# Fourteen earlier chunks as seven pairs of seven products, instead of two projected plainly and six pairs

### What does this kernel compute?

```python
h = rms_norm(x, g_pre)                       # x: 2048 tokens x 1024
proj = jnp.einsum('bsd,dc->bsc', h, w_in)    # rq, rk, rv, rg, aq, ak, av, ag
kv = jnp.einsum('bnjhd,hj,bnjhe->bnhde', kc, zeta, vc)      # per 128-token chunk
def step(state, kv_c):
    return chunk_decay[None, :, None, None] * state + kv_c, state
_, prev = lax.scan(step, jnp.zeros((bsz, nh, dk, dv), f32), jnp.moveaxis(kv, 1, 0))
cross = jnp.einsum('bnihd,hi,bnhde->bnihe', qc, xi, prev)   # the state of all earlier chunks
o = inner + cross                            # then group norm and SiLU gate
# beside it: sliding-window attention; both halves gated, projected, normed, added to x
```

### Which lines change?

The two plainly projected chunks become a seventh pair. Their projections, the loads and splits of their inputs, and the evacuations `keep_k` and `keep_v` go. TensorE goes from the last own unit right to P1 and P2 of the first pair, then P5. The weight sums are made earlier, between the splits of the weights: the raw tiles of the sums are loaded in among the weight blocks, the first one among those of the own queries (block 4), into two alternating homes. The first scaling of each raw tile (`t_gain`) and the copies of the turned blocks (`keep_turned`) go from VectorE to ScalarE. Row loads for the norms of later chunks move behind.

```diff
-PLAIN = 2
-PAIRS = (EARLY - PLAIN) // 2
+PAIRS = EARLY // 2
...
-PRODUCTS = [("P1", 0)]
+PRODUCTS = [("P1", 0), ("P2", 0)]
 for _s in range(PAIRS):
-    PRODUCTS += [("P5", _s), ("P6", _s), ("P2", _s), ("P7", _s)]
+    PRODUCTS += [("P5", _s), ("P6", _s)] + ([("P2", _s)] if _s else []) + [("P7", _s)]
...
-PIECES += [("w", b, p) for b in range(4, len(BLOCKS)) for p in range(W_PIECES)]
-PIECES += [("x", 3), ("n", 3), ("h", 2), ("n", 4), ("n", 5)]
+PIECES += [("w", b, p) for b in range(4, len(BLOCKS)) for p in range(W_PIECES)] + [("n", 3)]
...
-        t_pair = [flat(kv_sb[:, 1, :, :]) if j == 2 else kept_pair for j in range(HALF_KT)]
-        t_late = [s1_sb[:, :] if j == 2 else kept_late for j in range(HALF_KT)]
-        t_k = [kept_pair[:, 0:SEC], kept_pair[:, SEC:DM], kept_late, kept_pair[:, 0:SEC]]
+        t_pair = [(kept_pair, flat(k_t[:, :, :]))[j % 2] for j in range(HALF_KT)]
+        t_late = [(kept_late, s1_sb[:, :])[j % 2] for j in range(HALF_KT)]
+        t_k = [kept_pair[:, 0:SEC], kept_pair[:, SEC:DM], kept_late, v_sb[:, 0, :]]
...
                 if PIECES[n] == ("w", 4, 1):
+                    load_t(0)
+                if PIECES[n] == ("w", 4, 3):
                     sp.dma_start(cst[:, C_CAUSAL:], consts[:, C_CAUSAL:]).then_inc(const_in, 16)
                     sp.dma_start(sink[:, :], sinks.partition_broadcast(P)).then_inc(const_in, 16)
-                if PIECES[n] == ("w", 4, 3):
-                    load_t(0)
-                if PIECES[n] == ("w", 6, 3):
                     load_t(1)
-            load_rows(6)
+                if PIECES[n] == ("w", 6, 0):
+                    load_t(2)
+            load_t(3)
             load_a1(0)
             load_a2(0)
+            load_rows(4)
+            load_t4(3)
+            load_b1(0)
+            load_b2(0)
             for j in range(3):
                 load_t4(j)
...
             own_unit(6, 0)
+            spread_rho(0)
             own_unit(6, 1)
-            plain("v", 0)
             turn(7)
-            plain("v", 1)
+            product(nth_product("P1", 0) - 1)
+            product(nth_product("P2", 0) - 1)
             turn(8)
-            plain("k", 0)
-            spread_rho(0)
-            plain("k", 1)
-            plain_state(0)
-            product(0)
...
+            def t_gain(j):
+                v1 = t_pair[j][:, SEC:DM]
+                act.wait_ge(t_pair_in[j], 16)
+                nc.scalar.activation(v1, v1, ACT.Copy, scale=gain[:, j:j + 1]).then_inc(t_gained, 1)
...
             def t_make(j):
                 k1, v1, v2 = t_pair[j][:, 0:SEC], t_pair[j][:, SEC:DM], t_late[j]
                 g1, g2 = gain[:, j:j + 1], gain[:, HALF_KT + j:HALF_KT + j + 1]
-                dve.wait_ge(t_pair_in[j], 16)
-                nc.vector.tensor_scalar(v1, v1, g1, None, ALU.mult).then_inc(t_gained, 1)
                 dve.wait_ge(t_gained, j + 1)
```

More of the change, by code:

```diff
@@ L36 @@
 ROW_ORDER = [EARLY, EARLY + 1, PREV] + list(range(PREV))
-PLAIN = 2
-PAIRS = (EARLY - PLAIN) // 2
+PAIRS = EARLY // 2
 def chunk_a(s):
-    return OWN + PLAIN + 2 * s
+    return OWN + 2 * s
 def chunk_b(s):
@@ L134 @@
 PIECES = [("w", 2, 2), ("w", 2, 3), ("n", 0), ("n", 1)] + [("w", 3, p) for p in range(W_PIECES)] + [("n", 2)]
-PIECES += [("w", b, p) for b in range(4, len(BLOCKS)) for p in range(W_PIECES)]
-PIECES += [("x", 3), ("n", 3), ("h", 2), ("n", 4), ("n", 5)]
+PIECES += [("w", b, p) for b in range(4, len(BLOCKS)) for p in range(W_PIECES)] + [("n", 3)]
 HOMES = STAGES + 6
-HOME = [7, 8, 3, 0, 1, 2, 5, 6, 4] + [(3, 0, 1, 2, 4)[n % 5] for n in range(12)] + [1, 2, 4, 0, 1]
-A_STAGE, B_STAGE, N_STAGE = (HOME[PIECES.index(("n", n))] for n in (5, 3, 4))
-SPLIT = [("w", 2, 0), ("w", 2, 1)] + [p for p in PIECES if p[0] == "w"] + [("x", 3), ("h", 2)]
+HOME = [7, 8, 3, 0, 1, 2, 5, 6, 4] + [(3, 0, 1, 2, 4)[n % 5] for n in range(12)] + [1]
+A_PIECE, B_PIECE, N_PIECE = ("w", 6, 0), ("n", 3), ("w", 6, 3)
+A_STAGE, B_STAGE, N_STAGE = (HOME[PIECES.index(p)] for p in (A_PIECE, B_PIECE, N_PIECE))
+SPLIT = [("w", 2, 0), ("w", 2, 1)] + [p for p in PIECES if p[0] == "w"]
 OUT_PIECES = [(half, c, kp) for half in ("att", "ret") for c in range(2) for kp in range(2)]
@@ L370, in staged @@
                 return piece_home(n), (stage_in[HOME[n]], 16 * HOME[:n + 1].count(HOME[n]))
-            return stage[:, N_STAGE, :], (n_in, 16 * (piece[1] - 5))
+            return stage[:, N_STAGE, :], (n_in, 16 * (piece[1] - 3))
         def prev_late(part):
@@ L431, in evacuated @@
                     "rv": (rv_kept, t + 1)}[BLOCKS[b]]
-        def plain_bank(kind, i):
-            return proj[(len(BANKED) + 2 + PLAIN_UNITS.index((kind, i))) % 4]
         def left(g, part):
-            return x_sb[:, (3, 0, 1, 2, 4)[g % X_SLOTS], part, :, :]
+            return x_sb[:, (4, 0, 1, 2, 3)[g % X_SLOTS], part, :, :]
         def left_free(g):
             if g == 0:
-                return unit_done, OWN_UNITS
+                return unit_done, unit(AKAV, OWN)
             if g < X_SLOTS:
-                return unit_done, OWN_UNITS + (3 if g < 3 else 4)
+                return unit_done, unit(RK, 0 if g < 3 else 1)
             return product_done, g - X_SLOTS + 1
@@ L477, in out_bank @@
         def out_bank(t, c):
-            return proj[(2, 3, 0, 1)[2 * t + c]]
+            chain, fifth, second = BANKS[PAIRS - 1]
+            return proj[(second, 3, chain, fifth)[2 * t + c]]
         OUT_UNITS = [(0, 0), (0, 1), (1, 0), (1, 1)]
@@ L521, in load @@
                 home = piece_home(n)
[L522 to L528, removed]
+                sp.dma_start(home, source(PIECES[n])).then_inc(stage_in[HOME[n]], 16)
             def load_t(j):
@@ L532, in load_t @@
                     sp.wait_ge(split_lo, nth_split(("w", 2, 3)))
-                elif j == 2:
-                    sp.wait_ge(split_lo, nth_split(("w", 6, 3)))
+                elif j == 1:
+                    sp.wait_ge(split_lo, nth_split(("w", 3, 3)))
                 else:
-                    sp.wait_ge(t_lo, 2 if j == 1 else 4)
+                    sp.wait_ge(t_lo, 2 * (j - 1))
                 sp.dma_start(t_pair[j], w_pairs[j, :, :]).then_inc(t_pair_in[j], 16)
@@ L540, in load_t4 @@
             def load_t4(j):
-                sp.wait_ge(t_lo, 2 * HALF_KT)
                 if j == 3:
-                    sp.wait_ge(t4_lo, 1)
+                    sp.wait_ge(split_lo, nth_split(("w", 6, 2)))
+                else:
+                    sp.wait_ge(t_lo, 2 * (HALF_KT - 1))
                 sp.dma_start(t_k[j], w_k_late[j, :, :]).then_inc(t_k_in[j], 16)
             def load_rows(n):
-                sp.wait_ge(squared, n - OWN if n > 6 else 4 - OWN + 1)
+                if n == 4:
+                    sp.wait_ge(split_lo, nth_split(N_PIECE))
+                else:
+                    sp.wait_ge(squared, n - OWN)
                 sp.dma_start(stage[:, N_STAGE, :], source(("n", n))).then_inc(n_in, 16)
@@ L555, in load_a1 @@
                 if s == 0:
-                    sp.wait_ge(squared, 5 - OWN + 1)
+                    sp.wait_ge(split_lo, nth_split(A_PIECE))
                 else:
@@ L718, in turn, with add_state @@
                 mm.then_inc(turned, 1)
[L721 to L729, removed]
+            def add_state(s, i):
                 for h in range(RET_HEADS):
@@ L732, in add_state @@
                     mm = nc.tensor.matmul(ps_state[:, cols], k_sb[:, i, cols], v_sb[:, i, cols],
-                                          start=(first and h == 0), stop=last, skip_group_check=True)
+                                          start=(s + i + h == 0), stop=(s == PAIRS - 1), skip_group_check=True)
                 return mm
[L736 to L739, removed]
             def pair_state(s):
@@ L743, in pair_state @@
                 pe.wait_ge(va_kept, s + 1)
-                add_state(0, False, s == PAIRS - 1)
+                add_state(s, 0)
                 pe.wait_ge(kb_kept, s + 1)
                 pe.wait_ge(vb_kept, s + 1)
-                add_state(1, False, s == PAIRS - 1).then_inc(kv_summed, 1)
+                add_state(s, 1).then_inc(kv_summed, 1)
             def spread_rho(s):
@@ L751, in spread_rho @@
                 if s == 0:
-                    pe.wait_ge(v_kept, 2)
+                    pe.wait_ge(rv_kept, 2)
                 else:
@@ L761, in bank_ready @@
                 if p == "P1":
-                    pe.wait_ge(*((ka_kept, s) if s else (v_kept, 1)))
+                    pe.wait_ge(*((ka_kept, s) if s else (rv_kept, 1)))
                 elif p == "P5":
-                    pe.wait_ge(*((kb_kept, s) if s else (k_kept, 1)))
+                    pe.wait_ge(*((kb_kept, s) if s else (rk_scaled, 1)))
                 elif p == "P2":
-                    pe.wait_ge(*((va_kept, s) if s else (k_kept, 2)))
+                    pe.wait_ge(*((va_kept, s) if s else (rk_scaled, 2)))
                 elif p == "P6":
@@ L931, in _ @@
                     pair_state(s - 1)
-                else:
-                    plain_state(1)
```

(209 more changed lines are left out.)

36 lines of the change are left out of this document (2 added, 34 removed).

### Where does the old version spend its time?

The page is one execution under the profiler, slowest core; times in us unless marked ns, Lnnn a source line. Parts: engine busy times, 40 slices in busy tenths (PEclk is TensorE's granted clock), DMA queues, the critical chain, the costliest instruction groups (busy, mean ns, idle before and its releaser), DMA issues.

```text
span 285.7 us, 4801 instructions; the slowest of 8 cores (284.8 to 285.7 us)
## 1 busy us (share of the span) xinstructions
PE 276.0 (97%) x1379; PEld 227.7 (80%) x1379; DVE 193.0 (68%) x383; ACT 144.6 (51%) x308; POOL 14.1 (5%) x25
## 2 busy tenths in 40 slices
PE   7799999999999999999999999999999999999991
PEld 7589888788888888887877887787788788789880
DVE  2687582888989788768279378558837935529453
ACT  4777496957455445536367059238326614422030
POOL 0000200000000100001001002001000000001100
PEclk9999999999999999999999999999999999999997
DMA  6999998793996733335123323411104042725102
GB/s 151 319 311 344 337 271 309 189 278 99 252 295 217 192 101 112 110 92 155 52 72 112 111 73 111 112 37 54 60 0 147 3 143 81 208 84 161 63 37 110
DMA packets 16120, 42.62 MB, mean 149 GB/s; under 512 B 2016, under 2 KB 2144, under 8 KB 16096
## 3 DMA queue, kind: packets, MB, share of 16 engines
q1 hardware_dynamic: 15952, 42.32, 48.7%
q10 hardware_dynamic: 144, 0.00, 0.0%
HBM read 41.27 MB, written 1.05 MB: 148 GB/s over the span
## 4 chain that ended last, share of the span: by engine, by line
PE 91%; ACT 2%; DMA 2%; DVE 1%; issue 1%; SPq 0%; DVEq 0%; POOLq 0%; ACTq 0%
PE proj L793 41%; PE proj L668 24%; PE proj L887 8%; PE ps_state L732 4%; PE proj L692 3%; DMA biased<-first 2%; PE ps_pair L692 2%; PE ps_pair L809 1%; PE proj L832 1%; PE ps_turn L717 1%; ACT w_sb L1003 1%; PE ps_state L692 1%; PE ps_turn L820 1%; PE ps_pair L867 1%; PE ps_pair L864 1%
## 5 line engine op out<-in xcount | busy, mean ns | idle before, releaser
L793 PE MATMUL proj<-w_sb,x_sb 128*128 128x512 f32 x504 | 119.7, 394 | 0.3 <-ACT tok L1101 0.3
L793 PEld LDWEIGHTS proj<-w_sb,x_sb 128*128 128x128 f32 x504 | 93.2, 188 | 21.2 <-issue 2.4
L668 PE MATMUL proj<-w_sb,x_sb 128*128 128x512 f32 x336 | 79.6, 393 | 0.3 <-DVE w_sb L1278 0.3
L668 PEld LDWEIGHTS proj<-w_sb,x_sb 128*128 128x128 f32 x336 | 62.2, 188 | 13.3 <-issue 0.7
L1077 ACT CAST x_sb<-stage 128x512 fp32r<-128x512 f32 x30 | 18.1, 623 | 36.4 <-DVE stage L1385 35.1
L1414 DVE TENSOR_TENSOR x_sb<-stage,x_sb 128x512 fp32r<-128x512 f32 x30 | 20.3, 689 | 18.2 <-ACT x_sb L1077 18.1
L647 POOL TENSOR_TENSOR rs<-zs,minus_half 128x1 f32<-128x1 f32 x16 | 10.6, 672 | 188.5 <-DVE zs L1349 188.5
L1385 DVE TENSOR_TENSOR stage<-stage,proj 128x512 f32<-128x512 f32 x12 | 8.2, 683 | 13.1 <-PE proj L757 13.1
L994 ACT ACTIVATE stage<-stage 128x1024 f32<-128x1024 f32 x13 | 13.8, 1063 | 3.2 <-DMA stage<-x_rows 3.2
L732 PEld LDWEIGHTS ps_state<-kv_sb 128*128 128x128 f32 x112 | 13.7, 191 | 0.6
L1278 DVE SCALAR_TENSOR_TENSOR w_sb<-stage,gain,w_sb 128x512 fp32r<-128x512 f32 x18 | 12.4, 747 | 2.6 <-ACT w_sb L1003 2.6
(11 more groups left out here) (191 smaller groups left out, 345.9 us busy)
## 6 DMA issues: line engine op xcount, KB each, us to landing
stage<-x_rows SPq DMA_DIRECT2D x16, 512.0 KB, 4.4
stage<-x_turned SPq DMA_DIRECT2D x24, 256.0 KB, 2.9
stage<-w_blocks SPq DMA_DIRECT2D x9, 512.0 KB, 7.9
kv_sb<-w_blocks SPq DMA_DIRECT2D x5, 512.0 KB, 6.0
stage<-w_out_att SPq DMA_DIRECT2D x4, 512.0 KB, 4.1
stage<-w_out_ret SPq DMA_DIRECT2D x4, 512.0 KB, 4.0
stage<-first SPq DMA_DIRECT2D x6, 256.0 KB, 7.7
biased<-w_pairs SPq DMA_DIRECT2D x3, 512.0 KB, 6.9
```

What stands on the lines that cost most here:

```text
L668: mm = nc.tensor.matmul(bank[:, 0:width], rows(xp, k), w_part(b, wp, k), start=(first and k == ks[0] and xp + wp == 0), stop=(last and k = ...
L793: mm = nc.tensor.matmul(bank[:, :], left(g, xp)[:, k, :], w_sb[:, RIGHT_SLOT[p], wp, k, :], start=(p in ("P1", "P5", "P2") and k == 0 and ...
```

### What were the times without the change?

| what | before |
|---|---|
| time, median of 3 (lowest, highest) | 288.94 us (288.21, 289.25) |
| the profiled execution's own time | 287.46 us |
| its span (slowest core; cores 284.8 to 285.7) | 285.7 us |
| PE (TensorE matmul) busy | 276.0 us, 97%, 1379 instructions |
| DVE (VectorE) busy | 193.0 us, 68%, 383 instructions |
| ACT (ScalarE) busy | 144.6 us, 51%, 308 instructions |
| granted TensorE clock, cores | 0.993 to 0.999 |
| share of PE on the chain that ended last | 91% |

### Faster or slower?

The kernel now needs 2.2% more time.

| what | before | after |
|---|---|---|
| time, median | 288.21 us | 294.86 us |
| ratio, with its 95% interval | | 1.0215 (1.0187 to 1.0243) |
| span of the profiled execution, slowest core | 285.7 us | 293.3 us |
| spans of all cores | 284.8 to 285.7 us | 289.4 to 293.3 us |
| granted TensorE clock, cores | 0.993 to 0.999 | 0.982 to 0.990 |

The change makes the kernel slower: 6.65 us by the medians above, 2.15% by the ratio. Predicted was 286.5 us, 2.4 us less than the 288.94 that it started from.

What follows compares the result with a forecast made beforehand. The prediction took TensorE as the bound: from 288.94 us, twelve matmuls fewer save 2.8 us, with some tenths lost to waits for VectorE at P1 of the second pair or P4, giving 286.5 us, range 285.3 to 288.9.

Steps and rivals of the forecast that it cites:

- The saving: On TensorE: 96 plain-projection matmuls removed, 84 product matmuls added; twelve fewer at 0.231 us save 2.8 us.
- the first pair's inputs are ready 0 to 4 us before TensorE asks: VectorE before the first pair: its idle time plus work taken off it was claimed to make the inputs in time.
- T4's deadline: P4 wants weight sum T4 near 103.3 us; its last part was written at 118.3 before, so 15 us sooner.
- the 22 us of cover: TensorE's time on the plain chunks, during which weight sums T1 to T4 were made; the change removes it.
- The slower outcome that the prediction named: Packed VectorE queue runs 5 us late at P1 to P4, never regained: 291.2 us; all slower outcomes had chance 0.12.

### Why was the prediction wrong?

- **The saving was right.** Twelve matmuls fewer at 0.231 us are 2.8 us; they are saved, and nothing is lost behind the first pair. With the raw tiles of T4 loaded first and VectorE's T4 work cut to 4 columns, cores at full clock spanned 283.6 us against 285.3 before the change (medians): 2.8 less, and 1.1 more for one wait that is told below.
- **The step that failed is "the first pair's inputs are ready 0 to 4 us before TensorE asks".** They were late by 1.3 to 3.2 us at P1, the first product. The estimate added up VectorE's busy time and left out what its queue would wait for. T4's first raw tile was issued at 77.5 us behind 1,280 KB of other loads and landed at 85.0; VectorE stood 2.1 to 4.0 us in front of it (by core), with P1's left input behind it. With the loads of T4's first three raw tiles put ahead of the others the kernel took 291.0 us instead of 294.9. With the left inputs put ahead of T4 instead, and the loads as they were, it took 292.0. Either edit starts P1 within 0.3 us of its turn.
- **T4's deadline was met and still did harm.** The prediction looked for waits at P4, which reads T4, and at P1 of the second pair. P4 never waited for T4. The cost fell on what stands behind T4 in the queues: the second pair's scale (diag) and its first left input, and through ScalarE's queue the copy of P6's bank, the accumulator that P7 adds to. With the loads mended, VectorE was busy 12.5 of 13 us from 86 to 99, and TensorE still waited 0.3 to 0.9 us for diag and 2.8 at P7. With VectorE's T4 work cut to 4 columns as well the first wait went and the second fell to 1.1 us.
- **A cover was overlooked.** Before, P2 ran between P6 and P7 while ScalarE copied P6's bank. Moved ahead of P5, it leaves P7 with at least that copy: 1.08 us in the run with little T4 work. It is no free repair: with P2 put back, TensorE came to diag one product sooner and waited 2.9 us there (293.9 us in all, 291.6 with the loads mended).
- **The clock was left out.** Before the change the granted clock is 1.00 from 50 us to 112 us. After it, it falls to 0.50 to 0.53 for some us behind the waits. Behind the wait at P7 the 48 matmuls that took 11.16 us at full clock take 12.5 to 14.0 on seven cores: 1.3 to 1.6 us more on most, 2.8 on the slowest. Behind the wait at P1 the 24 matmuls of P1 and P2 take 7.0 to 8.6 us instead of 5.8 on four cores. The Trainium skill ("TensorE: Matmul & The Clock Gate", Part 1) has the gate at either half or full rate, set by how busy the array has been. Stretches at 0.50 and at 1.00 agree.

The main cause of the slowdown, then, is that the weight sum T4 stands in VectorE's queue ahead of the products' inputs at the point where the 22 us of cover, the 96 matmuls of the two plain chunks, were taken away: first as a wait for a late load, then as work, while P2's new place costs 1.1 us. The medians of the cores' spans close the sum. From the kernel after (290.4 us) the order of the loads takes 2.6 (287.8), and T4's work on VectorE 4.2, waits and clock together (283.6). Less the 1.1 at P7 that is 282.5, which is the kernel before (285.3) less the 2.8 saved. Of the device time, which goes by the slowest core, the order of the loads takes 3.9 us; for T4's work no whole execution tells it.

The strongest rival is that VectorE had simply too much work whatever the loads. It does not hold for the first part, which moving the loads alone removed. For the second part the time is shown by taking the work out, but how the work delays the products is shown only in part: with the loads mended, P2 put back and some 4 us of VectorE's work ahead of the second pair's scale gone, TensorE's wait for that scale fell from 2.9 to 1.9 us and not to nothing. VectorE then stood 2.1 us for ScalarE, and ScalarE 4.0 us for the row load of chunk 4. What the order of these queues costs by itself stays open.

The slower outcome that the prediction named, 291.2 us by a packed VectorE queue that is late by 5 us and never gives it back, came nearest. It had the engine and the queue right, was given 0.12 with all slower outcomes, and was 3.7 us too small: the waits came to 7.0 us on the worst core, one of them was a wait for a load and not packed work, and the clock came on top.

### What carries over to other kernels?

When cover is taken away, do not ask only whether each engine has enough idle time: write down its queue in order, with the landing time of each load that stands in it, and look at what stands behind the longest wait. A transfer has a place in two queues, the issuer's and the transfers'; here one load with its room free at 74.2 us sat behind another that waited for 75.6 us, and then behind 1,280 KB. And a product moved to fill one gap leaves one where it stood: name what it was hiding there before it moves.

### What was not expected of the hardware?

- Gaps of 2.8 to 2.9 us between matmuls, in a kernel that kept TensorE busy on both sides, were enough for the granted clock to halve on most cores, and, with the loads mended, P2 put back and little T4 work, a gap of 1.9 us was enough on three of eight cores (72 matmuls in 18.2 us instead of 16.6). Other cores went through such gaps at full clock: with the loads mended and P2 put back, one took 16.60 us for its 72 matmuls behind a gap of 2.90. So one and the same wait costs its own length on one core and 1.6 us more on the next, and the time goes by the slowest of eight.
- T4's first raw tile, a 256 KB load, took 7.5 us to land behind its batch, at 294 GB/s in the stretch from 80 to 86 us. With T4's tiles loaded first, the same tile was issued at 73.4 us, ahead of the batch, and was there before VectorE asked at 80.3. The Trainium skill ("DMA: Bandwidth & Descriptors", Queues, rings and completion order) says that each DMA engine consumes its descriptors in ring order; the late tile agrees.
